# First attention in paired PSUM banks with a diagonal of reciprocals, and a convolution projection made four outputs at a time

### What does this kernel compute?

```python
q, k, v, u, ga, gc = split(h @ w_in)             # 8 query heads, 2 key heads, width 128
k, v = concat([k, k_ctx]), concat([v, v_ctx])    # 512 + 256 keys
y_att  = attend(q, k, v) @ w_attn_o              # softmax(q k^T * 128**-0.5) v
g      = depthwise_conv(glu(u), 31 taps) + conv_b
y_conv = silu(layernorm(g)) @ w_conv_o
merged = sigmoid(ga) * y_att + sigmoid(gc) * y_conv
x      = x + g1 * (merged @ w_out)
...
def rmsnorm_modulate_peer(x): ...                # modulation c @ w_mod, expert layer, second layer
```

### What was edited?

In the attention the two banks of a step's scores become one pair: a single maximum over 768 columns with its sign turned (the scale goes into the queries' gain), a single exponential with one sum. The probabilities are no longer normalised on ScalarE. VectorE writes a diagonal of reciprocals, and TensorE turns a block by a plain float32 matmul with that diagonal in place of a transpose with the identity. The first job is issued before the first turn, and one job moves from step 27 to step 31. After the attention, eight chunks of `w_co`, five of `w_ao` and two of `w_o` have their low halves made on VectorE in place of GpSimd, as are the low halves of all eight normalised convolution blocks. `w_co` 0 to 3 are made together, the input block outermost. The chunks of `w_mod`, and with them the `modulation` calls, are spread differently among those of the projections.

```diff
-    for m, n in zip(range(5, 16), (0, 2, 3, 8, 12, 13, 17, 18, 22, 26, 27)):
+    for m, n in zip(range(5, 16), (0, 2, 3, 8, 12, 13, 17, 18, 22, 26, 31)):
...
+    p += [("w_co", m) for m in range(4)]
+    for m, mods in zip(range(4, 8), ((24, 25), (26, 27), (28, 29), ())):
+        p += [("w_mod", n) for n in mods] + [("w_co", m)]
...
-LOW_DVE = set(range(8)) | set(LATE) | set(range(DENSE, DENSE + 12 * NPARK))
+LOW_DVE = {CH[key] for key in [("w_ao", m) for m in range(3, 8)] + [("w_co", m) for m in range(8)] + [("w_o", 0), ("w_o", 1)]} | set(range(8)) | set(LATE) | set(range(DENSE, DENSE + 12 * NPARK))
...
             def turn1(n):
-                        t = e.transpose(o[:, (k - k0) * 128:(k - k0 + 1) * 128], P1[n % 3][:, k * 128:(k + 1) * 128],
-                                        ident[:, :])
+                        t = e.matmul(o[:, (k - k0) * 128:(k - k0 + 1) * 128], P1[n % 3][:, k * 128:(k + 1) * 128],
+                                     dgP[n % 3][:, :], start=True, stop=True)
...
+            gemm_T(jobs[0], XA, ("j", 0))
...
-            for cb in range(8):
-                gemm_T(("w_co", cb), XA, ("co", cb), conv_ready if cb == 0 else None)
+            held = [hold(("co", cb)) for cb in range(4)]
+            for k in range(8):
+                conv_ready(k)
+                for cb in range(4):
...
+                    t = mm3(o[:, :], hi[:, c], lo[:, c], XAh[:, k, :], XAl[:, k, :], k == 0, k == 7)
...
+            for cb in range(4, 8):
+                gemm_T(("w_co", cb), XA, ("co", cb))
...
-                for j, c0, w in ((0, 0, 512), (1, 512, 256)):
-                    u = USES["s", n, j]
-                    e.activation(P1[i][:, c0:c0 + w], bank[u.bank][:, 0:w], ACT.Exp, bias=ks[:, 3:4], scale=SC1,
-                                 accum_out=ks[:, 4 + j:5 + j]).then_inc(free[u.bank], 1)
+                e.activation(P1[i][:, :], pair[n % 2][:, 0:768], ACT.Exp, bias=ks[:, 3:4], scale=1.0,
+                             accum_out=ks[:, 4:5]).then_inc(free[u.bank], 1)
...
-                e.activation(P1[n % 3][:, :], P1[n % 3][:, :], ACT.Copy, scale=ks[:, 7:8]).then_inc(s["pnorm"], 1)
...
-                own(e.tensor_reduce(ks[:, 0:1], bank[u0.bank][:, :], AX, ALU.max))
+                e.tensor_reduce(ks[:, 3:4], pair[n % 2][:, 0:768], AX, ALU.max, negate=True).then_inc(s["neg"], 1)
...
-                t = own(e.tensor_reduce(ks[:, 1:2], bank[u1.bank][:, 0:256], AX, ALU.max))
...
-                t = own(e.tensor_tensor(ks[:, 2:3], ks[:, 0:1], ks[:, 1:2], ALU.max))
...
-                e.tensor_scalar(ks[:, 3:4], ks[:, 2:3], -SC1, None, ALU.mult).then_inc(s["neg"], 1)
...
-                t = own(e.tensor_tensor(ks[:, 6:7], ks[:, 4:5], ks[:, 5:6], ALU.add))
...
-                e.reciprocal(ks[:, 7:8], ks[:, 6:7]).then_inc(s["pinv"], 1)
+                e.tensor_scalar(dgP[n % 3][:, :], ident[:, :], ks[:, 7:8], None, ALU.mult).then_inc(s["pinv"], 1)
...
+            conv_normed(0)
+            conv_normed(1)
+            low_half(CH["w_co", 0])
+            low_half(CH["w_co", 1])
+            conv_normed(2)
+            conv_low(0)
+            low_half(CH["w_co", 2])
+            low_half(CH["w_co", 3])
+            for cb in range(3, 8):
+                conv_normed(cb)
+                conv_low(cb - 2)
...
+            modulation(24, 26)
+            low_half(CH["w_co", 4])
+            modulation(26, 30)
```

More of the change, by code:

```diff
@@ L70, in stream_plan @@
     p += [job for job in attention_jobs() if job]
-    for i, w in enumerate(("w_ao", "w_co", "w_o", "w_pq")):
-        for m in range(8):
-            p += [(w, m), ("w_mod", 16 + 8 * i + m)]
+    for m in range(8):
+        p += [("w_ao", m), ("w_mod", 16 + m)]
+    p += [("w_co", m) for m in range(4)]
+    for m, mods in zip(range(4, 8), ((24, 25), (26, 27), (28, 29), ())):
+        p += [("w_mod", n) for n in mods] + [("w_co", m)]
+    for m in range(8):
+        p += [("w_o", m)] + [("w_mod", n) for n in ((30 + 2 * m, 31 + 2 * m) if m < 2 else (32 + m,))]
+    for m in range(8):
+        p += [("w_pq", m), ("w_mod", 40 + m)]
     p += [("w_pq", m) for m in range(8, 16)]
@@ L199, in psum_plan, with scores @@
         use(("qT", h), 6 + h % 2)
-    for n in range(2):
-        for i in range(2):
-            use(("s", n, i), 2 * (n % 2) + i)
+    def scores(n):
+        use(("s", n, 0), 2 * (n % 2), 1, 2)
+        use(("s", n, 1), 2 * (n % 2) + 1, 0, 0)
+    scores(0)
+    scores(1)
     for n, job in enumerate(attention_jobs()):
@@ L206, in psum_plan @@
         if n + 2 < 32:
-            for i in range(2):
-                use(("s", n + 2, i), 2 * (n % 2) + i)
+            scores(n + 2)
         if job:
@@ L217, in psum_plan @@
         use(("ao", cb), (0, 1, 2, 3, 6, 7, 0, 1)[cb])
-    for w in ("co", "wo"):
-        for cb in range(8):
-            use((w, cb), cb % 4)
+    for cb in range(8):
+        use(("co", cb), (2, 3, 6, 7, 0, 1, 2, 3)[cb])
+    for cb in range(8):
+        use(("wo", cb), cb % 4)
     for tb in range(4):
@@ L368 @@
     "xtb",
-    "actg", "pnorm", "sc", "scc", "ssq", "kst", "sq", "gb", "pexp", "sgas", "sgcs", "sqc", "cRh", "mRh", "hch", "hxh", "h2h", "h3h",
+    "actg", "sc", "scc", "ssq", "kst", "sq", "gb", "pexp", "sgas", "sgcs", "sqc", "cRh", "mRh", "hch", "hxh", "h2h", "h3h",
     "wexp", "prodh", "pexp2", "sil", "tmh", "lam", "ltv", "sqd",
-    "h2g", "h3g", "cRg", "ohA",
+    "h2g", "h3g", "ohA",
 )
@@ L384, in build @@
         free = [ctx.enter_context(nc.semaphore(f"s_free{i}")) for i in range(8)]
-        bank = [ctx.enter_context(nc.psum_tensor(f"bank{i}", [128, 512], F32)) for i in range(8)]
+        pair = [ctx.enter_context(nc.psum_tensor(f"pair{i}", [128, 1024], F32)) for i in range(2)]
+        bank = [pair[i // 2][:, i % 2 * 512:i % 2 * 512 + 512] for i in range(4)]
+        bank += [ctx.enter_context(nc.psum_tensor(f"bank{i}", [128, 512], F32)) for i in range(4, 8)]
         def at(name, kb, shape, dt=F32):
@@ L431, in build @@
         gb = [at(f"gb{i}", FB + 67 + 2.25 * i, [128, 542]) for i in range(2)]
-        pkg = [at(f"pkg{i}", FB + o, [128, 512]) for i, o in enumerate((58, 60, 34))]
+        pkg = [at(f"pkg{i}", FB + o, [128, 512]) for i, o in enumerate((58, 60, 34))] + [at("pkg3", 68, [128, 512])]
         P1 = [at(f"P1_{i}", FB + o, [128, 768]) for i, o in enumerate((28, 31, 64))]
+        dgP = [at(f"dgP{i}", 70 + 0.5 * i, [128, 128]) for i in range(3)]
         PT = [at("PT0", FB + 6, [128, 6, 256]), at("PT1", FB + 58, [128, 6, 256])]
@@ L528, in build @@
         GATE_OF = {n: int(job[1]) for n, job in enumerate(jobs) if job and job[0] == "w_g"}
-        PKG = [m % 2 for m in range(4)] + [0] + [2] * 11
+        PKG = [m % 2 for m in range(4)] + [0] + [2] * 10 + [3]
         PKG_N = [PKG[:m + 1].count(PKG[m]) for m in range(16)]
@@ L605, in sync_program @@
                     loads(JOB[n] + 4)
-                if n in GATE_OF:
+                if n in GATE_OF and n < 31:
                     store_gate(GATE_OF[n])
-            loads(CH["w_ao", 1] + 1)
+            loads(CH["w_ao", 3])
             for i in range(3):
@@ L612, in sync_program @@
             e.dma_start(sga[:, :, :], gg[0:8].rearrange("m p t -> p m t")).then_inc(s["sga"], 16)
-            loads(CH["w_ao", 7] + 1)
+            store_gate(15)
+            loads(CH["w_co", 3])
+            e.wait_ge(s["pkg3"], 16)
             e.dma_start(sgc[:, :, :], gg[8:16].rearrange("m p t -> p m t")).then_inc(s["sgc"], 16)
@@ L618, in sync_program @@
             loads(CH["w_o", 7] + 4)
-            e.wait_ge(s["cRv"], 4)
-            e.wait_ge(s["cRg"], 4)
+            e.wait_ge(s["cRv"], 8)
             e.dma_start(keys[:, :, :], a["keys"]).then_inc(s["keys"], 16)
@@ L686, in sync_program @@
             e.wait_ge(s["wd1"], 16 * 6)
-            for i in range(3):
+            for i in range(4):
                 e.wait_ge(s[f"pkg{i}"], 16 * PKG.count(i))
@@ L852, in scores1 @@
                 for i, c0, w in ((0, 0, 512), (1, 512, 256)):
-                    o, done = hold(("s", n, i))
+                    o, _ = hold(("s", n, i))
+                    done = full[2 * (n % 2)]
                     e.matmul(o[:, 0:w], qT[:, h, qb * 128:(qb + 1) * 128], kT[:, h // 4, c0:c0 + w],
@@ L882, in tensor_program @@
                     scores1(n + 2)
-                if job:
+                if n and job:
                     gemm_T(job, XA, ("j", n))
@@ L893, in merge_att @@
                 gemm_T(("w_ao", cb), XB, ("ao", cb))
-            for cb in range(6):
+            for cb in range(7):
                 merge_att(cb)
@@ L902, in tensor_program @@
             t.then_inc(done, 1)
-            merge_att(6)
             o, _ = hold(("var",))
@@ L910, in conv_ready @@
             def conv_ready(k):
[L911 to L916, removed]
-                gemm_T(("w_co", cb), XA, ("co", cb), conv_ready if cb == 0 else None)
+                e.wait_ge(s["cRv"], k + 1)
+            held = [hold(("co", cb)) for cb in range(4)]
+            for k in range(8):
```

(99 more changed lines are left out.)

18 lines of the change are left out of this document (4 added, 14 removed).

### What does the profiler show before the change?

One profiled execution on the slowest core, in us unless ns is written; L12 is line 12 of the kernel. 1 busy time (PEld: TensorE's weight loads), 2 busy tenths in 40 slices (PEclk: granted clock), 3 DMA queues, 4 the chain that ended last, 5 costly groups with the idle time before them and its releaser, 6 DMA issues. The chain is left out here.

```text
span 2283.7 us, 29764 instructions
## 1 busy us (share of the span) xinstructions
PE 2139.4 (94%) x10685; PEld 1832.0 (80%) x10685; DVE 1698.7 (74%) x3444; ACT 942.9 (41%) x1544; POOL 964.6 (42%) x633
## 2 busy tenths in 40 slices
PE   6998899896989999989989999999999999899988
PEld 3886677665768999989978988888988888777767
DVE  5876887887460999999868888887888887745243
ACT  3445555434233443444423333333333333445572
POOL 0341122124434565789944444444444542442222
PEclk9999999998999999999999999999999999899999
DMA  7332011154632454546799999999999996221111
GB/s 297 102 93 74 33 61 65 44 187 155 232 131 91 143 162 153 173 153 225 264 359 360 350 336 333 352 353 339 360 359 340 350 359 221 97 80 57 39 56 47
DMA packets 177137, 455.84 MB, mean 200 GB/s; under 512 B 13792, under 2 KB 80736, under 8 KB 175328
## 3 DMA queue, kind: packets, MB, share of 16 engines
q1 hardware_dynamic: 136912, 293.57, 37.7%
q0 software_dynamic: 36864, 134.23, 15.8%
q10 hardware_dynamic: 3216, 26.15, 3.0%
HBM read 409.86 MB, written 44.04 MB: 199 GB/s over the span
## 5 line engine op out<-in xcount | busy, mean ns | idle before, releaser
L1735 POOL TENSOR_TENSOR Rl<-raw,Rh 128x1024 fp32r<-128x1024 f32 x171 | 447.8, 2624 | 795.4 <-ACT Rh L1236 795.0
L709 PE MATMUL bank<-XAh,Rh 128*128 128x384 f32 (+1 forms) x1472 | 537.2, 365 | 38.1 <-POOL Rl L1735 15.3
L1236 ACT ACTIVATE Rh<-raw 128x1024 fp32r<-128x1024 f32 x380 | 399.9, 1056 | 338.5 <-DMA raw<-in_u 108.9
L711 PE MATMUL bank<-XAh,Rl 128*128 128x384 f32 (+1 forms) x1472 | 523.0, 355 | 0.0
L710 PE MATMUL bank<-XAl,Rh 128*128 128x384 f32 (+1 forms) x1472 | 522.8, 355 | 0.0
L709 PEld LDWEIGHTS bank<-XAh,Rh 128*128 128x128 f32 x1472 | 281.3, 191 | 61.6 <-issue 20.0
L710 PEld LDWEIGHTS bank<-XAl,Rh 128*128 128x128 f32 x1472 | 281.3, 191 | 18.2
L711 PEld LDWEIGHTS bank<-XAh,Rl 128*128 128x128 f32 x1472 | 280.3, 190 | 18.4
L1778 POOL DMA_INDIRECT ga<-in_v,eid x128 | 181.3, 1416 | 204.4 <-DVE y L2388 187.0
L1778 POOL DMA_INDIRECT ga<-in_un,eid x128 | 172.7, 1349 | 220.9 <-DVE act L2380 197.1
L1826 DVE TENSOR_TENSOR Rl<-raw,Rh 128x1024 fp32r<-128x1024 f32 x197 | 242.1, 1229 | 2.5 <-ACT Rh L1236 2.5
(11 more groups left out here) (285 smaller groups left out, 3286.2 us busy)
## 6 DMA issues: line engine op xcount, KB each, us to landing
raw<-in_u SPq DMA_DIRECT2D x128, 512.0 KB, 8.3
raw<-in_v SPq DMA_DIRECT2D x128, 512.0 KB, 6.2
wd<-wb ACTq DMA_DIRECT2D x12, 2048.0 KB, 7.3
wg<-wd SPq DMA_DIRECT2D x30, 768.0 KB, 10.8
raw<-in_w_mod SPq DMA_DIRECT2D x32, 512.0 KB, 4.5
raw<-in_w_in SPq DMA_DIRECT2D x32, 512.0 KB, 3.6
gd<-pk SPq DMA_DIRECT2D x64, 192.0 KB, 1.9
gt<-gd SPq DMA_DIRECT2D x16, 768.0 KB, 11.5
```

The lines of the kernel that those rows point to most:

```text
L709: e.matmul(o, sh, mh, start=first, stop=False)
L711: return e.matmul(o, sl, mh, start=False, stop=last)
L1236: e.activation(Rh[:, r % NRING, :], raw[:, n % NRAW, :], ACT.Copy).then_inc(s["hi"], 1)
L1735: e.tensor_tensor(Rl[:, r % NRING, :], raw[:, n % NRAW, :], Rh[:, r % NRING, :].bitcast(F32), ALU.subtract).then_inc(s["lo"], 1)
```

### How fast was the old version?

| what | value |
|---|---|
| measured time, median of 3 | 2286.78 us |
| the profiled execution's own time | 2285.51 us |
| its span in the trace | 2283.7 us |
| TensorE matmuls (PE) busy | 2139.4 us (94%) |
| VectorE (DVE) busy | 1698.7 us (74%) |
| ScalarE (ACT) busy | 942.9 us (41%) |
| GpSimd (POOL) busy | 964.6 us (42%) |
| mean granted clock of TensorE | 0.978 |

### Faster or slower?

The kernel now needs 1.3% less time.

The changed kernel took 2257.71 us (median of 4 runs, 2255.03 to 2260.32), beside 2288.22 us (2285.72 to 2289.8) for the kernel before on the same chip: the ratio is 0.9868 with a 95% interval of 0.9849 to 0.9886, some 30 us faster. The profiled execution took 2255.03 us, with a span of 2253.2 us.

A forecast was written before the change was run, and what follows sets the result against it. It took TensorE as nearly full in the attention (45.15 of 50 us), VectorE close behind, and the layer norm as holding the projections after it; 2286.8 - 5 - 13 = about 2269 us, range 2252 to 2286.

The forecast's parts named there:

- three reasons named for the attention: Attention: normalisation gone, job banks drained sooner, fewer small VectorE operations; most of 27 us of TensorE idle time can go.
- The second reason: Attention: job banks are drained sooner, against TensorE's idle time of 12.1 us before job matmuls.
- The second pass of the turns: Attention: a plain float32 matmul leaves two records per turned block, adding up to 28 us, some 22 expected.
- The forecast of 5 us off in the attention: Attention: TensorE trades idle time, most of 27 us, for some 22 us of matmul time: 5 us off.
- four projections made together take 13 us off: Behind the attention: four convolution projections run while the norm feeds them and end some 3 us after it: 13 us off.
- low halves on VectorE shorten the waits for GpSimd: Behind the attention: waits a little shorter, but four low halves ahead start the norm some 3 us later; together 12 to 13 off.
- The strongest way to the other side: Doubled turns cost 28 us, half the attention's waits stay, late low halves eat projections' gain: about 2301 us; chance of slower 0.12.

### Why the time was predicted rightly and for the wrong reasons

The forecast was 2269 us with a range of 2252 to 2286; the kernel took 2257.7 us, 30 us less than before where 18 were forecast. Two stretches changed. The attention, from the first score matmul to the first matmul of the attention output's projection, took 257.2 us in place of 274.5: 17.4 us less, where 5 were forecast. What lies behind it, to the first matmul with the experts' keys, took 274.2 us in place of 286.2: 12.0 us less, where 12 to 13 were forecast. Direction and range held. That the second figure agrees is luck, since the main reason named for it was worth nothing.

**The main cause is the single maximum of a step's scores.** Before, VectorE took the maximum of 512 columns, that of 256, the larger of both and its scaled negative, the last two needing what was before them, and with a tap of the convolution after each of the first three. Its timeline in the kernel before (start, us, line, operation):

```profile
303.98 0.68 DVE L2071 TENSOR_REDUCE sml<-bank 128x1 f32<-128x512 f32 x1
304.58 2.30 DVE L2047 SCALAR_TENSOR_TENSOR cout<-gb,vecs,cout 128x512 f32<-128x512 f32 x1
306.80 0.41 DVE L2074 TENSOR_REDUCE sml<-bank 128x1 f32<-128x256 f32 x1
307.14 0.74 DVE L2047 SCALAR_TENSOR_TENSOR cout<-gb,vecs,cout 128x512 f32<-128x512 f32 x1
307.80 0.15 DVE L2077 TENSOR_TENSOR sml<-sml 128x1 f32<-128x1 f32 x1
307.91 0.75 DVE L2047 SCALAR_TENSOR_TENSOR cout<-gb,vecs,cout 128x512 f32<-128x512 f32 x1
308.58 0.15 DVE L2080 TENSOR_SCALAR sml<-sml 128x1 f32<-128x1 f32 x1
```

From 303.98 to 308.73 us the exponential of that step could not start: 4.75 us, of which the four operations are 1.39. This is one of the longest of the 32 steps; the median is 3.19 us. In the changed kernel it is one operation:

```profile
320.29 0.95 DVE L2079 TENSOR_REDUCE sml<-pair 128x1 f32<-128x768 f32 x1
```

The exponential, the reciprocal, the turn and the values follow from it, in engines that each work in order; a later maximum makes TensorE wait at turns and at jobs, and VectorE itself for the values. With paired banks, ScalarE's normalisation and transposes the kernel took 2253.3 us; with two maxima put back into that, and nothing else, 2275.8 us, and its attention grew from 248.0 to 272.4 us, TensorE's idle time there from 15.1 to 34.6 us, while VectorE's busy time grew by 7.9 us only. So it is the length of the chain that costs more than the load. With two exponentials put back instead it took 2254.5 us. This was tried in the variant without diagonals; that the maximum has the same worth beside them was not run, nor were the four operations without the taps between them. The Trainium skill, "VectorE: DVE Perf Modes", section "Rules for kernel authors", says of chained operations of VectorE to minimise their count. The trace agrees, and adds that here the taps between them take more of the chain than the operations do (1.39 of 4.75 us above).

**Of the three reasons named for the attention, the first failed.** The forecast held that TensorE's idle time can go because ScalarE's normalisation goes away, because job banks are drained sooner, and because VectorE loses small operations in every step. It laid 14.9 us of waits to the first and 12.1 us to jobs; the third, which holds the single maximum, got no size. For the first it read the releaser of the turns' waits, ScalarE's pass, as their cause; that pass stood at the end of a chain that started late (the turns waited for it 18.0 us with two maxima and 9.9 us with one). With the normalisation put back on ScalarE, and one maximum, the kernel was no slower (2253.3 us) and the attention 9 us shorter than in the changed kernel. Nor is that owed to the turns alone: in a kernel with the same transposes, which writes VectorE's diagonals in place of ScalarE's pass but leaves the division out of its output, the attention was as long (248.4 us against 248.0). The second reason, the order of the jobs, is worth 7 us of the attention beside pairs and diagonals (264.6 us with it undone, against 257.2).

**The second pass of the turns was sized rightly, its effect on the path was not.** Forecast were 22 us of matmul time; TensorE's busy time in the attention differs by 19.7 us between the diagonal and the transpose. Only 8.8 us show in the attention's length, as the kernel with transposes has 10.9 us more idle time. The whole kernel shows 4 to 6 us of the diagonal's price, which the intervals do not separate from nothing; both kernels with transposes are 3.3 us longer behind the attention, for which no run shows a reason.

**The forecast of 5 us off in the attention left out the clock.** The attention lost 17.4 us: 28.3 us of idle time, less 10.9 us of added busy time. That the added 19.7 us of matmul time appear as 10.9 is the clock: before, its mean was 0.96, with stretches of 25 us at 0.86 and 0.93 where a gap of 3 to 7 us lay (6.64 us before the first turn, 4.42 and 3.19 us before jobs); after, no gap is over 1.4 us and it is 1.00. The same 1065 matmul records take 241.7 us busy before, 237.8 at a mean of 0.98 (with two maxima) and 232.9 at 0.99 (with one): 8.8 us less. The Trainium skill, "TensorE: Matmul & The Clock Gate", Part 1, says that the throttled clock is the default and activity releases it. The trace agrees: before, the granted clock was 0.86 from 179.1 to 204.1 us, with TensorE busy for 17.95 of these 25 us, and 1.00 in the next 25 us, with 24.72 us busy. Behind a wait of 12.85 us (to 529.96 us, before) TensorE's matmuls started 0.43 us apart at first and 0.23 us apart later, its two levels of 1.2 and 2.4 GHz.

**That four projections made together take 13 us off failed.** With the outputs made one at a time the kernel took 2257.5 us against 2257.7. The sum assumed that the norm feeds TensorE as slowly as before, over 21.8 us, so that three projections would still stand behind it. But the changed order of VectorE's work shortened the norm to 15.4 us, and TensorE had not been held by the norm at first: it stood for 12.85 us until GpSimd's low half of the projection's first chunk, which ScalarE rounded only behind the fourth normalised block. **That low halves on VectorE shorten the waits for GpSimd "a little" was the larger term.** TensorE's waits behind the attention for low halves (what waited, for what: us in all, times, longest), before:

```profile
PE bank L709 <- POOL Rl L1735: 20.7, 5, 12.8
...
PE bank L709 <- POOL XAl L1750: 1.9, 1, 1.9
...
PE bank L709 <- DVE XBl L2097: 1.4, 1, 1.4
```

and in the changed kernel, where GpSimd ends none of them any more:

```profile
PE pair L722 <- DVE XAl L2176: 4.8, 1, 4.8
...
PE pair L722 <- DVE XBl L2212: 3.2, 2, 2.2
...
PE pair L722 <- DVE XBl L2098: 0.9, 1, 0.9
```

With ScalarE's rounding of the first chunk put late again, and the low halves of the first four chunks back on GpSimd, the kernel took 2269.3 us, 11.8 us more than with the outputs made one at a time alone. TensorE stood 10.43 us for the same low half in place of 5.45 for the norm's, and the stretch grew by 6.3 us. So half of the 12.0 us is shown by a run; the rest, which the other low halves moved to VectorE and the `w_mod` chunks spread differently may share, was not taken apart.

**The strongest way to the other side**, doubled turns with half of the waits still there, did not come: the waits went, for another reason than was thought.

The parts do not add up one by one. With two banks in the attention and all the rest but the diagonals changed, the kernel took 2283.3 us, 5 us less than before; the attention was then 277.5 us long, so that without pairs the order of the jobs gained nothing there, and only 6.1 of the 12.0 us were left behind it.

### What carries over to other kernels?

When an engine in order interleaves filler work with a chain that others wait for, count the time from the chain's first operation to its last with the filler in between: one operation in place of four was worth 24.4 us of the attention where VectorE's busy time changed by 7.9 us. Ask of each wait not only who released it last but when that engine's own chain began, and whether the releaser is simply late in a program's order: here the attention was as long with ScalarE's pass as without it, and GpSimd's low half was late by order. And before a matmul is made denser, look whether gaps in front of it hold the clock down: closing them took 28.3 us of idle time away here, and 8.8 us of busy time with it.

### What did the runs show of the hardware?

A float32 matmul of 128 columns leaves two records where a float32 transpose leaves one: 384 and 192 records for the same blocks, 48.3 and 27.8 us busy. With transposes the granted clock was 0.99 with either kind of normalisation, with the plain matmuls 1.00. A tap of 0.75 us took 2.3 us where a subtract of GpSimd ran beside it: in the kernel before from 304.58 us for 2.30, GpSimd from 303.38 for 2.96; in the run with two maxima from 304.28 us for 2.31, GpSimd from 303.65 for 2.40. Both taps ended 0.54 us after GpSimd. Such a tap lay inside the chain of the maximum shown above and made it 4.75 us long in place of 3.19.
